# Router logits from raw rows and centred, scaled router weights in a two-layer decoder trunk

## The chip, the cores and the metric

The kernel runs on one core of one Trainium2 chip. The metric is device microseconds (us) of one execution; the value compared is the median over several executions.

## The reference

The trunk has two layers on x of 512 tokens by 1024 features, float32. Each layer is

```
x <- LN(alpha*x + mixer(x));   x <- LN(alpha*x + MoE(x))
```

with alpha = sqrt(2). Layer 0's mixer has mLSTM and retention heads, layer 1's is dilated attention. The MoE has 32 experts with 256 hidden features, and every token uses two of them. What the router does:

```
def layer_norm(x, g, b):
    mu  = mean(x);  var = mean((x - mu)^2)
    return (x - mu) * rsqrt(var + 1e-5) * g + b

def route(h, router_w, router_bias):
    aff = sigmoid(h @ router_w)              # 512 x 32
    sel = aff + router_bias                  # 4 groups of 8 experts
    # group with the largest sum of its two best; the two best inside it
    # gate = aff of the two, divided by their sum
```

With r = rsqrt(var + eps), the logits are h @ W = r * (x - mu) @ (g*W) + b @ W. The subtraction of mu can be moved into the weights: (x - mu) @ V = x @ (V - colmean(V)), where V = g*W. That is the identity that the change uses.

## The kernel before, in words

The 512 tokens are four tiles (t = 0..3) of 128 rows (the 128 partitions). Each engine has a hand-written order of instructions (one Python function per engine), and semaphores join them. The engine blocks begin at these lines: SP L411, POOL (gpsimd) L555, ACT (scalar) L690, DVE (vector) L985, PE (tensor) L1622.

*End of a mixer.* PE accumulates the output projection in PSUM: bank 4c+t holds tile t, half c (512 features) of the 1024. In layer 0 this is `out_and_logits` (L1747), eight blocks of twelve matmuls (`out_tile`, L1719); in layer 1 it is `odd_out` (matmuls at L2099), called in a loop at L2159. A block that completes a tile raises `tile_out`, the last ones raise `unit_done`.

*Add and normalise.* On DVE, `out_norm` (L1227) adds the residual to both halves of a tile (`scalar_tensor_tensor`, L1236), takes statistics (L1225), aggregates them (L1241) and takes the reciprocal root by three Newton steps of small chained instructions (`rsqrt`, L1001), once for tiles 0 to 2 and once for tile 3. L1245 makes the shift, minus mean times r. ACT's `router` (L814) then normalises each row in place (`normalise`, L818), and stores the tile to a table of rows in HBM (`h_rows`, L821).

*Logits.* PE turns each normalised tile with eight 128x128 transposes (`turn_normed`, L1733), ACT and DVE copy the two halves to `ht` (L825, L1255), and when all four are there `logits` (L1741) multiplies them with the scaled router weights: 32 matmuls that the trace shows as 64 records. ACT applies the sigmoid with the bias logits `bwc` (L836), PE turns the result back (L1745). The scaled weights and bias logits come from DVE at L1171 to L1174 and PE at L1671, early in layer 0's mixer.

*Routing.* `route` on DVE (L1272) is a chain of small instructions from `sel` (L1277) to `tok` (L1348), with two short visits to PE (L1867/L1870 counts, L1877 tables). After the logits and again after the tables PE runs `keep_warm(4)` (L1630): matmuls whose results nobody reads.

*Experts.* POOL's `dispatch` (L631) gathers rows of `h_rows` by token number (`gather`, L639). It first waits for all stored rows (`rows_out`, L648) and for `tok` (`tb_ready`, L649). PE turns the gathered rows (L1887), then for each pair q of experts does gate and up (L1899), residual (L1919) and down (L1927). Weights pass through three slots; SP reloads a slot when `gu_done` says that pair q-3 has read it.

*SP's order around the change* (L515 to L528 and L536 to L547): some weights of pairs 0 to 2 are loaded during the mixer. When `unit_done` says that the output projection is complete, SP issues the last six megabyte-sized loads of the preload (L449; in layer 1 four at L449 and two at L454). Behind them in SP's queue is `load_extra` (L436): it waits for `rows_out`, since its first target `wgx` (L440, two loads of 1 MB) lies over the tile `h`; then it waits for the third gather and loads `wdx` (L443).

## Time and profile before

| | us |
|---|---|
| median of three executions | 1171.73 |
| lowest, highest | 1168.15, 1175.6 |
| profiled execution, from first to last instruction (span) | 1169.4 |
| PE busy, share of the span | 1073.6, 92% |

The profile states no other time of its own execution than its span, so the span is the base of all sums on the trace, and the median lies 2.3 us above it. Engines are PE (TensorE matmuls), PEld (its weight loads), DVE (VectorE), ACT (ScalarE), POOL (GpSimd) and SP (its queue is written SPq). L818 is line 818. In the rows, `x8` counts instructions merged in one row, `<-` after a bracket names what the engine had waited for, and PEclk 1.00 is a granted TensorE clock of 2.4 GHz, 0.50 one of 1.2 GHz. An execution has two router stages: about 258 to 315 us (layer 0) and 845 to 898 us (layer 1).

### The profile page before, as it was taken

How to read it: one execution, taken by the hardware profiler on the slowest of the kernel's cores; microseconds unless marked ns; L12 is line 12 of the kernel's file. 1: busy time of each engine (PE TensorE's matmuls, PEld its weight loads, DVE VectorE, ACT ScalarE, POOL GpSimd, SP SyncE). 2: the span in 40 equal slices, each digit the busy share in tenths (PEclk: the TensorE clock that was granted, in tenths of full speed). 3: DMA queues.
4: the chain of work that ended last, by engine and by line, in shares of the span. 5: the costliest groups of instructions: out<-in, count | busy, mean ns of one | idle time of the engine just before them, and what ended most of it. 6: DMA issues, size and time to landing. Idle time of an engine off the chain costs nothing.

```text
span 1169.4 us, 14893 instructions
## 1 busy us (share of the span) xinstructions
PE 1073.6 (92%) x5710; PEld 679.7 (58%) x5710; DVE 555.0 (47%) x1319; ACT 291.1 (25%) x506; POOL 116.6 (10%) x163
## 2 busy tenths in 40 slices
PE   7999999998599989997799999999985999899972
PEld 6888888887243333332688988888862333333320
DVE  3863576546633323334845344436466333333337
ACT  3343313132022112212322332323421211121110
POOL 5000000000211111111000000000001111111110
PEclk9999999999899989999999999999997999899987
DMA  8364334287789999996423222221696899999934
GB/s 210 104 136 81 72 73 126 101 348 291 287 321 424 424 423 425 424 423 245 163 72 128 89 72 73 73 72 38 226 389 247 344 423 425 424 424 424 423 130 185
DMA packets 73336, 285.93 MB, mean 245 GB/s; under 512 B 10984, under 2 KB 27384, under 8 KB 47536
## 3 DMA queue, kind: packets, MB, share of 16 engines
q1 hardware_dynamic: 57520, 234.90, 53.2%
q10 hardware_dynamic: 4896, 31.46, 6.5%
q0 software_dynamic: 10848, 18.61, 4.7%
q8 instruction: 46, 0.75, 0.3%
q14 instruction: 26, 0.21, 0.1%
HBM read 281.77 MB, written 23.08 MB: 261 GB/s over the span
## 4 chain that ended last, share of the span: by engine, by line
PE 68%; DMA 16%; DVE 6%; SPq 5%; ACT 3%; issue 1%; ACTq 0%; POOL 0%; POOLq 0%; DVEq 0%
PE bank L2031 14%; PE bank L1696 14%; PE bank L1899 13%; DMA wgu<-in_w_up 11%; PE bank L1927 5%; SPq L449 3%; PE bank L1919 2%; PE bank L2066 2%; DMA y<-y_rows 2%; PE bank L1714 2%; SPq L454 2%; PE bank L1887 2%; PE bank L2099 2%; PE bank L1800 2%; DMA raw<-in_w_in_even 2%; PE bank L1785 1%
## 5 line engine op out<-in xcount | busy, mean ns | idle before, releaser
L1899 PE MATMUL bank<-wgu,xgt 128*64 128x512 f32 x992 | 233.0, 609 | 19.6 <-DMA wgu<-in_w_up 16.2
L1899 PEld LDWEIGHTS bank<-wgu,xgt 128*64 128x64 f32 x992 | 77.5, 140 | 160.7 <-issue 150.6
L998 DVE TENSOR_TENSOR wl<-raw,wh 128x2048 fp32r<-128x2048 f32 x37 | 84.8, 2291 | 129.6 <-ACT wh L702 129.6
L1927 PE MATMUL bank<-wd,htt 128*64 128x512 f32 x496 | 116.9, 598 | 0.0
L702 ACT ACTIVATE wh<-raw 128x2048 fp32r<-128x2048 f32 x37 | 70.7, 1912 | 153.2 <-PE bank L1696 98.5
L1382 DVE TENSOR_TENSOR hh<-sg,bank 128x256 f32<-128x256 f32 x32 | 13.5, 421 | 161.8 <-ACT sg L853 161.8
L1387 DVE COPY yt<-bank 128x512 f32<-128x512 f32 x32 | 22.1, 692 | 138.3 <-PE bank L1927 138.3
L1927 PEld LDWEIGHTS bank<-wd,htt 128*64 128x64 f32 x496 | 33.8, 136 | 79.1 <-issue 79.1
L853 ACT ACTIVATE sg<-bank 128x256 f32<-128x256 f32 x32 | 12.3, 384 | 212.5 <-PE bank L1899 212.5
L2031 PE MATMUL bank<-xt_hi,wh 128*128 128x512 f32 x160 | 63.4, 396 | 0.6 <-DVE qg L1516 0.6
L2031 PE MATMUL bank<-xt_hi,wl 128*128 128x512 f32 x160 | 62.3, 389 | 0.0
L2031 PE MATMUL bank<-xt_lo,wh 128*128 128x512 f32 x160 | 62.3, 389 | 0.0
L845 ACT ACTIVATE xgt<-bank,lnt 128x128 f32<-128x128 f32 x136 | 51.0, 462 | 44.0 <-PE bank L1887 44.0
L1919 PE MATMUL bank<-xs,ident 128*128 128x512 f32 x128 | 60.2, 593 | 0.0
L1696 PE MATMUL bank<-xt_hi,wh 128*128 128x512 f32 x128 | 51.3, 401 | 2.3 <-DVE xt_lo L993 2.3
L1374 DVE TENSOR_SCALAR xgt<-bank,lnt 128x128 f32<-128x128 f32 x136 | 46.5, 405 | 12.4 <-PE bank L1887 12.3
L646 POOL MEMSET xg<- 128x1024 f32 x6 | 5.5, 952 | 454.6 <-PE bank L1745 454.6
L1696 PE MATMUL bank<-xt_hi,wl 128*128 128x512 f32 x128 | 50.6, 395 | 0.0
L1696 PE MATMUL bank<-wh,xt_hi 128*128 128x512 f32 x128 | 50.5, 395 | 0.0
L1696 PE MATMUL bank<-xt_lo,wh 128*128 128x512 f32 x128 | 50.5, 394 | 0.0
L863 ACT ACTIVATE yt<-bank 128x512 f32<-128x512 f32 x32 | 19.1, 597 | 126.0 <-PE bank L1927 115.9
L633 POOL DMA_INDIRECT y_rows<-yt,td x20 | 27.7, 1384 | 227.9 <-ACT yt L863 130.3
(353 smaller groups left out, 1913.6 us busy)
## 6 DMA issues: line engine op xcount, KB each, us to landing
wgu<-in_w_gate SPq DMA_DIRECT2D x62, 1024.0 KB, 21.0
wgu<-in_w_up SPq DMA_DIRECT2D x62, 1024.0 KB, 23.9
wd<-in_w_down SPq DMA_DIRECT2D x36, 1024.0 KB, 25.2
wd<-in_w_down ACTq DMA_DIRECT2D x26, 1024.0 KB, 10.5
raw<-in_w_in_even SPq DMA_DIRECT2D x15, 1024.0 KB, 8.0
raw<-in_w_in_odd SPq DMA_DIRECT2D x28, 512.0 KB, 4.4
y<-y_rows SPq DMA_DIRECT2D x8, 1024.0 KB, 8.9
h<-in_x SPq DMA_DIRECT2D x8, 512.0 KB, 4.8
```

The source lines that it names most:

```text
L449: sp.dma_start(wgu[s][:, b, i, :, :].rearrange("p k f -> p (k f)"), w[l][ds(e, 1)].rearrange("a (p k) f -> p (a k f)", p=P)).then_inc(wgu_ ...
L454: sp.dma_start(wd[s][:, b, :, :].rearrange("p k n -> p (k n)"), w_down[l][ds(e, 1)].rearrange("a (p k) n -> p (a k n)", p=P)).then_inc(wd_ ...
L633: pool.indirect_dma_start(out=y_rows[l], out_offset=bass.IndirectOffsetOnAxis(ap=at, axis=0), in_=yt[par][:, :], in_offset=None, bounds_ch ...
L702: act.activation(wh[slot][:, :, :], raw_of(u, slot)[:, :, :], ACT.Copy).then_inc(w_hi, 1)
L845: ins = act.activation(xgt[:, k, :], bank[0][:, k * P:(k + 1) * P], ACT.Identity, scale=lnt[:, l, 0, k:k + 1], bias=lnt[:, l, 1, k:k + 1])
L998: dve.tensor_tensor(wl[slot][:, :, :], raw_of(u, slot)[:, :, :], wh[slot][:, :, :], ALU.subtract)\
L1374: ins = dve.tensor_scalar(xgt[:, k, :], bank[1][:, (k - 4) * P:(k - 3) * P], lnt[:, l, 0, k:k + 1], lnt[:, l, 1, k:k + 1], ALU.mult, ALU.add)
L1696: ins = pe.matmul(bank[i][:, :], a, b, start=(k == 0 and n == 0), stop=(k == 7 and n == 2))
L1899: ins = pe.matmul(bank[2][B * b:B * (b + 1), :], xgt[:, k, B * b:B * (b + 1)], w, start=(k == 0), stop=(k == KT - 1))
L1919: pe.matmul(bank[5 + n][:, :], ident[:, :], xs[:, n * C:(n + 1) * C], start=True, stop=False)
L1927: ins = pe.matmul(bank[5 + n][B * b:B * (b + 1), :], htt[:, k, B * b:B * (b + 1)], w[:, n * 512:(n + 1) * 512], start=False, stop=(k == 1))
L2031: ins = pe.matmul(bank[i][:, :], a, b, start=(k == 0 and n == 0), stop=(k == 7 and n == 2))
```

## The change

The router no longer reads normalised rows.

- Early in layer 0's mixer DVE makes gain-scaled and bias-scaled copies of the router weights and sums over k (`router_sums`); one PE matmul with a matrix of ones sums over partitions and spreads the result (`router_columns`); DVE subtracts the column means (`centre_router`) and keeps the bias logits `bwb`. PE's `bias_logits` and the four copies to `bwc` go.
- PE turns each *added* tile (`turn_added`) and three of the four turns stand between blocks of the output projection. ACT alone copies all eight halves (`keep_turned`), DVE copies none.
- Per tile, `logit_parts` writes four partial sums in four column groups; ACT copies them; one matmul with `fold` adds them with tokens on partitions. DVE applies r and bias (`logits`), ACT the sigmoid for all tiles. The transpose back goes.
- DVE counts tiles 0, 1 and tiles 2, 3 in pairs; of tile 3 one half is added when it is complete.
- ACT normalises and stores the four tiles after the sigmoid, not before the logits.
- Small loads on POOL share one semaphore, `late_in`; several other semaphores are merged. POOL waits for `raw_ps` instead of `aff_ps` before it clears its gather buffers.

The diff, cut to its core:

```diff
 # SP, load_extra
                 sp.wait_ge(rows_out, 16 * NT * (l + 1))
-                sp.wait_ge(rt_ps, NT * (l + 1))
+                sp.wait_ge(rt_ps, 2 * NT * (l + 1))
 # POOL
-            pool.memset(sel4[:, :, :], 0.0)
+            pool.memset(ones[:, :], 1.0)
...
-                pool.wait_ge(aff_ps, l + 1)
+                pool.wait_ge(raw_ps, NT * (l + 1))
 # ACT, router(l)
                 def normalise(t):
-                    act.wait_ge(stat_ready, 2 * l + (1 if t < 3 else 2))
+                    act.wait_ge(stat_ready, 2 * l + t // 2 + 1)
...
                 def keep_turned(t):
-                    act.wait_ge(rt_ps, NT * l + t + 1)
-                    act.activation(ht[:, 0:4, ...], bank[t][:, :]..., ACT.Copy).then_inc(rt_a, 1)
+                    for half in range(2):
+                        act.wait_ge(rt_ps, 2 * (NT * l + t) + half + 1)
+                        act.activation(ht[:, 4 * half:4 * half + 4, ...],
+                                       bank[4 * half + t][:, :]..., ACT.Copy).then_inc(rt_a, 1)
+
+                def keep_logits(t):
+                    act.wait_ge(lg_ps, NT * l + t + 1)
+                    act.activation(logit_t[:, t, :], bank[t][:, 0:P], ACT.Copy).then_inc(lt_ready, 1)
 
                 act.activation(warm[:, :], one[0:1, 0:1], ACT.Sigmoid)
-                for t in range(3):
-                    normalise(t)
-                keep_turned(0)
-                normalise(3)
-                for t in range(1, NT):
-                    keep_turned(t)
-                act.wait_ge(lg_ps, l + 1)
-                act.activation(afft[:, :], bank[0][:, 0:P], ACT.Sigmoid, bias=bwc[:, l:l + 1])...
+                keep_turned(0)
+                keep_turned(1)
+                keep_turned(2)
+                keep_logits(0)
+                keep_logits(1)
+                keep_turned(3)
+                keep_logits(2)
+                keep_logits(3)
+                act.wait_ge(z_ready, l + 1)
+                act.activation(aff[:, :, :], zl[:, :, :], ACT.Sigmoid).then_inc(aff_ready, 1)
+                for t in range(NT):
+                    normalise(t)
 # DVE, early
+                dve.tensor_reduce(fold[:, :], ident[:, :].rearrange("p (g e) -> p e g", e=E), AX.X, ALU.add)
...
+            def router_sums():
+                dve.wait_ge(late_in, ALL_LATE)
+
+                def scaled_by(dst, l, i, n):
+                    link(dve.tensor_tensor(dst[:, :, :], rw[:, :, :], lnt[:, l, i, :, None]..., ALU.mult))
+                    return dve.tensor_reduce(wsum[:, n, :], dst[:, :, :]..., AX.X, ALU.add)
+
+                link(scaled_by(rwb, 0, 1, 2))
+                link(scaled_by(rwb, 1, 1, 3))
+                link(scaled_by(rwg1, 1, 0, 1))
+                scaled_by(rw, 0, 0, 0).then_inc(rw_sums, 1)
+
+            def centre_router():
+                dve.wait_ge(small_ps, SUMS)
+                dve.tensor_copy(bwb[:, :, :], bank[7][:, 2 * E:4 * E]...)
+                for l, w in enumerate((rw, rwg1)):
+                    ins = dve.scalar_tensor_tensor(w[:, :, :], bank[7][:, None, E * l:E * (l + 1)]...,
+                                                   -1.0 / D, w[:, :, :], ALU.mult, ALU.add)
+                ins.then_inc(rwg_ready, 1)
...
-            dve.wait_ge(bw_ps, 1)
-            for t in range(NT):
-                dve.tensor_copy(bwc[E * t:E * (t + 1), :], bank[5][0:E, 0:2])
-            link(dve.tensor_tensor(rwg1[:, :, :], rw[:, :, :], lnt[:, 1, 0, :, None]..., ALU.mult))
-            dve.tensor_tensor(rw[:, :, :], rw[:, :, :], lnt[:, 0, 0, :, None]..., ALU.mult)...
+            router_sums()
             split_unit(6, 0)
             split_unit(7, 1)
+            centre_router()
             split_unit(8, 0)
 # DVE, out_norm(l); add, scale_of, shift_of and tile_stats are the instructions of before
+                def logits(t):
+                    dve.wait_ge(raw_ps, NT * l + t + 1)
+                    return dve.scalar_tensor_tensor(zl[:, t, :], raw_bank(t)[:, 0:E], rstd[:, t:t + 1],
+                                                    bwb[:, l, :], ALU.mult, ALU.add)
...
-                for t in range(3):
-                    add_and_count(t)
-                scale_of(0, 3)
-                add_and_count(3)
-                scale_of(3, 1)
-                for t in range(NT):
-                    dve.wait_ge(rt_ps, NT * l + t + 1)
-                    dve.tensor_copy(ht[:, 4:8, ...], bank[4 + t][:, :]...).then_inc(rt_d, 1)
+                add_and_count(0)
+                add_and_count(1)
+                scale_of(0)
+                shift_of(0)
+                add_and_count(2)
+                dve.wait_ge(tile_out, 4 * l + 4)
+                link(add(3, l))
+                tile_stats(3, l)
+                dve.wait_ge(unit_done, (U_WOUT2 if l else U_WOUT + 2) + 4)
+                add(3, 1 - l).then_inc(h_added, 1)
+                dve.wait_ge(h_added, NT * (l + 1))
+                link(tile_stats(3, 1 - l))
+                scale_of(2)
+                for t in range(NT):
+                    ins = logits(t)
+                ins.then_inc(z_ready, 1)
+                shift_of(2)
 # DVE, route(l)
-                link(dve.tensor_copy(aff[:, :, :], bank[1][:, 0:P]...))
 # PE
-            def turn_normed(l, t):
-                pe.wait_ge(n_ready, NT * l + t + 1)
+            def turn_added(l, t):
+                pe.wait_ge(h_added, NT * l + t + 1)
                 for k in range(KT):
                     ins = pe.transpose(bank[t + k // 4 * 4][...], h[:, t, k:D:KT], ident[:, :])
-                ins.then_inc(rt_ps, 1)
+                    if k % 4 == 3:
+                        ins.then_inc(rt_ps, 1)
...
+            def logit_parts(l, t):
+                for k in range(KT):
+                    if k % 4 == 0:
+                        pe.wait_ge(rt_a, 2 * (NT * l + t) + k // 4 + 1)
+                    g = slice(E * (k % 4), E * (k % 4 + 1))
+                    ins = pe.matmul(bank[t][g, 0:P], (rwg1 if l else rw)[:, k, :], ht[:, k, t * P:(t + 1) * P],
+                                    start=(k < 4), stop=(k >= 4))
                 ins.then_inc(lg_ps, 1)
+
+            def raw_logits(l, t):
+                pe.wait_ge(lt_ready, NT * l + t + 1)
+                pe.matmul(raw_bank(t)[:, 0:E], logit_t[:, t, :], fold[:, :], ...).then_inc(raw_ps, 1)
+
+            def all_logits(l):
+                pe.wait_ge(rwg_ready, 1)
+                logit_parts(l, 0)
+                logit_parts(l, 1)
+                turn_added(l, 3)
+                logit_parts(l, 2)
+                raw_logits(l, 0)
+                raw_logits(l, 1)
+                logit_parts(l, 3)
+                raw_logits(l, 2)
+                raw_logits(l, 3)
 # PE, out_and_logits(l, ...)
                 tile(2, 0)
+                turn_added(l, 0)
                 tile(2, 1)
+                turn_added(l, 1)
                 tile(3, 0)
+                turn_added(l, 2)
                 tile(3, 1)
-                normed_logits(l)
+                all_logits(l)
 # PE, the loop of layer 1
             for t in range(NT):
-                odd_out(t, 1, range(0 if t else 3, 4))
-                last = odd_out(t, 0, range(2 if t else 3, 4))
+                right = odd_out(t, 1, range(0 if t else 3, 4))
...
+                if t >= 2:
+                    turn_added(1, t - 1)
+                left = odd_out(t, 0, range(2 if t else 3, 4))
...
+                if t == 1:
+                    turn_added(1, 0)
-            normed_logits(1)
+            all_logits(1)
```

## Rows read from the trace of the kernel before

**Rows 1.** The page: GB/s of DMA in 40 slices of 29.2 us.

```profile
GB/s 210 104 136 81 72 73 126 101 348 291 287 321 424 424 423 425 424 423 245 163 72 128 89 72 73 73 72 38 226 389 247 344 423 425 424 424 424 423 130 185
```

**Rows 2.** The chain that ended last, in order of time: start us, us, what.

```profile
66.44 32.87 PE bank L1696 x144
...
258.25 16.33 PE bank L1723 x72
...
282.91 1.98 PE bank L1733 x8
...
288.72 1.99 PE bank L1741 x64
...
307.65 4.38 DMA xg<-h_rows,tok
```

**Rows 3.** Timeline, layer 0's router: start us, us, engine, line, op.

```profile
280.05 1.29 DVE L1236 SCALAR_TENSOR_TENSOR h<-h,bank 128x512 f32<-128x512 f32 x2
...
281.37 1.29 DVE L1225 BATCH_NORM_STATS2 stat<-h 128x6 f32<-128x512 f32 x2
...
281.62 1.24 ACT L818 ACTIVATE h<-h,nmr,rstd 128x1024 f32<-128x1024 f32 x1 [0.44 <-ACT h L818]
...
285.06 0.16 DVE L1245 SCALAR_TENSOR_TENSOR nmr<-mv,rstd 128x1 f32<-128x1 f32 x1
...
290.73 0.37 ACT L836 ACTIVATE afft<-bank,bwc 128x128 f32<-128x128 f32 x1 [2.12 <-PE bank L1741]
...
291.62 0.29 DVE L1277 TENSOR_TENSOR sel<-bank,rb 128x128 f32<-128x128 f32 x1 [3.00 <-PE bank L1745]
...
306.51 0.18 DVE L1348 TENSOR_SCALAR tok<-td 128x31 int32<-128x31 int32 x1
```

**Rows 4.** Timeline, layer 1's router: DVE and PE.

```profile
875.04 0.29 DVE L1277 TENSOR_TENSOR sel<-bank,rb 128x128 f32<-128x128 f32 x1 [3.00 <-PE bank L1745]
...
895.16 1.04 PE L1887 MATMUL bank<-ident,xg 128*128 128x128 f32 x8
```

**Rows 5.** Timeline of SP's queue: start us, us to issue, line, transfer.

```profile
280.04 0.33 SPq L449 DMA_DIRECT2D wgu<-in_w_gate  x1
...
302.73 0.33 SPq L440 DMA_DIRECT2D wgx<-in_w_gate  x1
...
862.09 0.33 SPq L449 DMA_DIRECT2D wgu<-in_w_gate  x1
...
886.11 0.33 SPq L440 DMA_DIRECT2D wgx<-in_w_gate  x1
```

**Rows 6.** DMA from 282 to 302 us; q1 is SP's queue, q10 ACT's.

```profile
q1 hardware_dynamic: 821, 6.06, 75.0%
q10 hardware_dynamic: 575, 2.10, 25.8%
```

**Rows 7.** DMA from 287 to 289 us, all the six loads still outstanding.

```profile
q1 hardware_dynamic: 80, 0.52, 63.7%
q10 hardware_dynamic: 80, 0.31, 37.4%
```

**Rows 8.** Gathers at 307.7 and 346.7 us, us to landing.

```profile
DMA to landing us min/median/max: 4.4/4.4/4.4
...
DMA to landing us min/median/max: 11.3/11.3/11.3
```

**Rows 9.** PE timeline: keep_warm and the end of its wait, layer 0.

```profile
305.84 5.91 PE L1630 MATMUL bank<-dist,ident 128*128 128x512 f32 x8
312.07 1.16 PE L1887 MATMUL bank<-ident,xg 128*128 128x128 f32 x8 [0.32 <-DMA xg<-h_rows,tok]
```

**Rows 10.** Windows: from:to, length, busy PE PEld DVE ACT POOL, PEclk, DMA, GB/s.

```profile
427.00:428.00 1.00, 0.12 (x2) 0.12 (x4) 0.18 (x1) 0.00 (x0) 0.05 (x1) 0.50 1.07 451
```

**Rows 11.** The chain, layer 0's experts.

```profile
427.88 9.72 PE bank L1899 x32
...
444.36 6.87 PE bank L1899 x32
```

More of the change, by code:

```diff
@@ L118, in trunk @@
         xs = spare.take("xs", [P, D], f32)
+        router_z = Zone(12 * KB, 4 * KB)
+        logit_t = router_z.take("logit_t", [P, NT, P], f32)
+        rwb = router_z.take("rwb", [P, KT, E], f32)
+        wsum = router_z.take("wsum", [P, 4, E], f32)
         low = Zone(BASE - 4 * KB, KB)
@@ L123, in trunk @@
         lnt = low.take("lnt", [P, 2, 2, KT], f32)
-        bwc = low.take("bwc", [P, 2], f32)
         lnx = low.take("lnx", [P, 2, KT], f32)
@@ L145, in trunk @@
         rwg1 = Zone(const.at + KB, KB).take("rwg1", [P, KT, E], f32)
-        sel4 = const.take("sel4", [4, NH, P], f32)
+        router_z = Zone(const.at, KB)
+        ones = router_z.take("ones", [P, P], f32)
+        bwb = router_z.take("bwb", [P, 2, E], f32)
+        fold = router_z.take("fold", [P, E], f32)
+        const.at += 2 * KB
         cwr = Zone(const.at, 4 * KB).take("cwr", [5, D], f32)
@@ L250, in trunk @@
         aff = z.take("aff", [P, NT, E], f32)
-        afft = z.take("afft", [P, P], f32)
+        zl = z.take("zl", [P, NT, E], f32)
         gs = z.take("gs", [P, NT, 8], f32)
@@ L355, in trunk @@
         near_ready = sem("distances_ready")
-        s2_ready, sb_ready, nm_ready, p_ready = (sem(s) for s in
-            ("odd_scores", "odd_biased", "odd_neg_max", "odd_weights"))
+        s2_ready, nm_ready, p_ready = (sem(s) for s in ("odd_scores", "odd_neg_max", "odd_weights"))
         t_ready, pta, ptd, o2_ready = (sem(s) for s in
@@ L380, in turned, with raw_bank @@
             return bank[b][:, k % 2 * 256:(k % 2 + 1) * 256]
+        def raw_bank(t):
+            return bank[0 if t == 3 else 4 + t]
         def wait_ln(eng, t):
@@ L1227, in out_norm @@
             def out_norm(l):
-                def add_and_count(t):
-                    if t < 3:
-                        dve.wait_ge(tile_out, 3 * l + t + 1)
-                    else:
-                        dve.wait_ge(unit_done, (U_WOUT2 if l else U_WOUT + 2) + 4)
-                    for c in range(2):
-                        hs = h[:, t, c * C:(c + 1) * C]
-                        ins = dve.scalar_tensor_tensor(hs, hs, ALPHA, bank[4 * c + t][:, :], ALU.mult, ALU.add)
-                    link(ins)
-                    for s in range(2):
-                        ins = tile_stats(t, s)
-                    link(ins)
-                    link(dve.bn_aggr(mv[:, t, :], stat[:, 2 * t:2 * t + 2, :]))
@@ new lines, in add_and_count @@
+                def add_and_count(t):
+                    dve.wait_ge(tile_out, 4 * l + t + 1)
+                    add(t, 0)
+                    add(t, 1).then_inc(h_added, 1)
+                    dve.wait_ge(h_added, NT * l + t + 1)
+                    tile_stats(t, 0)
+                    link(tile_stats(t, 1))
+                add_and_count(0)
[4 more added lines that the diff above has]
+                dve.wait_ge(tile_out, 4 * l + 4)
@@ L1274, in route @@
                 link(dve.memset(gs[:, :, :], -BIG))
-                dve.wait_ge(rw_in, 32)
-                dve.wait_ge(aff_ps, l + 1)
-                link(dve.tensor_tensor(sel[:, :, :], bank[1][:, 0:P].rearrange("p (t e) -> p t e", e=E), rb[:, None, :].to_broadcast([P, NT, E]), ALU.add))
+                dve.wait_ge(late_in, ALL_LATE)
+                dve.wait_ge(aff_ready, l + 1)
+                link(dve.tensor_tensor(sel[:, :, :], aff[:, :, :], rb[:, None, :].to_broadcast([P, NT, E]), ALU.add))
                 for t in range(NT):
@@ L1664, in u_cols, with router_columns @@
                     ins = pe.transpose(bank[4][:, 64 * t:64 * t + 64], rows[:, t * P:(t + 1) * P], ident[0:64, 0:64])
-                ins.then_inc(uc_ps, 1)
-            def bias_logits():
-                pe.wait_ge(rw_in, 32)
-                pe.wait_ge(lnt_in, 4 * 16)
-                for k in range(KT):
-                    ins = pe.matmul(bank[5][0:E, 0:2], rw[:, k, :], lnt[:, :, 1, k], start=(k == 0), stop=(k == KT - 1))
-                ins.then_inc(bw_ps, 1)
+                ins.then_inc(small_ps, 1)
+            def router_columns():
+                pe.wait_ge(rw_sums, 1)
+                pe.matmul(bank[7][:, 0:4 * E], ones[:, :], wsum[:, :, :].rearrange("p n e -> p (n e)"),
+                          start=True, stop=True).then_inc(small_ps, 1)
             def even_part(u, tiles):
@@ new lines, in raw_logits @@
+            def raw_logits(l, t):
+                pe.wait_ge(lt_ready, NT * l + t + 1)
+                pe.matmul(raw_bank(t)[:, 0:E], logit_t[:, t, :], fold[:, :], start=True, stop=True)\
+                  .then_inc(raw_ps, 1)
+            def all_logits(l):
[9 more added lines that the diff above has]
+                raw_logits(l, 3)
@@ L1758, in out_and_logits @@
                 tile(2, 0)
+                turn_added(l, 0)
                 tile(2, 1)
+                turn_added(l, 1)
                 tile(3, 0)
+                turn_added(l, 2)
                 tile(3, 1)
-                normed_logits(l)
-            def normed_logits(l):
-                pe.wait_ge(rwg_ready, 1)
-                for t in range(NT):
-                    turn_normed(l, t)
-                logits(l)
+                all_logits(l)
             def scores(n):
```

103 lines of the change are left out of this document (50 added, 53 removed).

## The prediction

> **What bounds the kernel now.** I read the chain that ended last first, because the busy shares mix stages. Through layer 0's mixer it is PE alone: 144 matmuls in one piece, no other engine between them [rows 2]; the reader is to see that DVE, ACT and POOL have slack there. In the experts it is DMA: the memory moves 424 GB/s in slice after slice, from about 350 us to 530 us, and again in layer 1 [rows 1]. Such a stream starts when pair 0 has been multiplied, since only then SP may reload a slot, and it ends after its bytes. So what moves the start of pair 0 moves the end of the layer by the same amount. Between mixer and pair 0 lies the router: 280.0 us (258.25 + 16.33 for 72 matmuls, 0.227 each, and 24 more) to 312.07, the turn of the first gathered rows, where PE had waited 0.32 us for the gather [rows 2, 9]. In layer 1 it is 862.06 to 895.16, and there the turn shows no wait: PE was busy with keep_warm until then [rows 4].
>
> Then I read the timeline for the pieces, and SP's queue beside it. Two things must be done before a gather can start: `tok` is written and all rows are stored. `tok` is ready at 306.69, and the gather goes out at 307.65, 0.96 later [rows 2, 3]. The rows are stored at 302.7: that is the moment at which SP, which waits for them, issues `wgx` [rows 5]. The margin is 4.0 us. In layer 1 `tok` comes at 890.1 (875.04 plus the 15.1 from `sel` to `tok` of layer 0 [rows 3, 4]) and the rows at 886.1 [rows 5]: again 4.0.
>
> **Early part.** PE loses eight small matmuls and gets one of 128 columns: by the router's own small ones, 1.99 us for 32 [rows 2], 0.5 goes and 0.1 to 0.4 comes. I take -0.3. DVE gets ten instructions of at most 256 elements and loses four tiny ones. A 512-element one takes 0.65 (two in 1.29 [rows 3]), so at most 6.5 us in three places, likeliest 4. They lie beside PE's unbroken run and cost nothing; without the cover they would cost these 4. The one semaphore for all small loads makes early waits stricter, but POOL issues them together at the start of this mixer, before its other work, and the first to wait is `router_sums`, behind three chunks of the projection: 0, and a few us at most if one were late.
>
> **Turning ahead.** Three turns of eight transposes go between blocks of the output projection. A turn took 1.98 in the chain of before but 1.16 at 312.07 with its drain [rows 2, 9]; inside PE's dense run I take the faster, 1.1. The projection ends 3 x 1.1 = 3.3 us later: 283.3 and 865.4. The tiles are added in time, since DVE adds a tile in 1.29 and counts it in 1.29 [rows 3] and has at least one block of 2.72 for it.
>
> **The chain behind the projection.** Half a tile to add (0.65) and to count (0.65), one link (0.05); aggregation and root took 2.4 (281.37 + 1.29 to 285.06 [rows 3]) and get 0.2 for a second aggregation; four `logits`, no row of before has them, at 0.2 by the 0.18 of `tok`'s 31 elements (0.16 to 0.29 each by the rows there); sigmoid 0.37 and 0.1 of waits [rows 3]: 5.3 us. `sel` comes at 283.3 + 5.3 = 288.6 in place of 291.62, and at 870.7 in place of 875.04 [rows 3, 4]. PE's branch is ready before that: two `logit_parts` (0.5 each by 1.99 for four tiles [rows 2]), the last turn 1.1 to 2.0, ACT's half copy 0.6 (half of L818's 1.24), parts 0.5, copy 0.37, fold 0.1 to 0.4: 3.7 to 4.9. So `tok` would come 3.0 us earlier in layer 0 and 4.3 in layer 1, at 303.7 and 885.8. All of before's normalising (1.24 a tile), DVE's copies and the transpose back are out of this chain.
>
> **What takes their place.** Nothing was free about the row stores. SP's six last preload transfers wait for the end of the projection, so they too start 3.3 us later. Before, they and the four stores of 512 KB were in flight together: from 282 to 302 q1 moved 6.06 MB and q10 2.10 MB, nearly all there was, and the rows landed as both ended, 22.7 us after SP's issue (280.04 to 302.73), 24.0 in layer 1 (862.09 to 886.11) [rows 5, 6]. The two queues gave one packet for one: 80 and 80 in 287 to 289, 0.52 and 0.31 MB [rows 7]. Now the stores come behind the sigmoid: ACT takes about 1.65 per tile (1.24 and the issue), so they go out at 289.9 to 294.8 instead of 281.2 to 286.7. By then more than half of the weights are still to come, the stores get about a third of the bytes, and the DMA engines have no gap: the whole ends when its bytes are through, 3.3 us later than before. `rows_out` is at 302.73 + 3.3 = 306.0; since the stores now finish last of all, which in layer 0 they did not, I add 1.0 there: 307.0. Layer 1: 889.4. Both are behind `tok` now, by 3.3 and 3.6 us. The gather goes out 0.96 later: 307.95 (before 307.65), and 890.35.
>
> The Trainium skill's page "DMA: Bandwidth & Descriptors", section "Queues, rings and completion order", says that a DMA engine goes round its queue rows packet by packet; the trace agrees (80 and 80 packets). If a queue were instead served until empty, the rows would come sooner or later by up to 5 us, and the sum would move by the same.
>
> **The gather itself.** SP issues 2 MB of `wgx` at the same `rows_out`, and POOL needs 0.96 longer, so the gather is behind it. Before, `wgx` had 4.9 us of lead and the gather landed in 4.4; in the saturated stream a gather lands in 11.3 [rows 8]. Bounds: +0 and, since only 2.1 MB are ahead (5 us at 424 GB/s [rows 1], 1 to 1.5 of them gone before the gather's first packet), +3.5. The row nearest to this, 4.4, had half of `wgx` beside it, the 11.3 a full stream; I take the middle, +1.8. Pair 0's turn starts at 307.95 + 4.4 + 1.8 = 314.15 (+2.1 on 312.07). In layer 1 with the same landing it starts at 890.35 + 6.2 = 896.55 (+1.4 on 895.16).
>
> **PE's clock.** keep_warm(4) starts with the tables, 3.0 us earlier, and ends at 308.8 (311.75 before [rows 9]), 891 in layer 1. PE then sits idle for some 5.4 us in each layer. After 3.8 us of waiting the granted clock was 0.50, the 1.2 GHz level [rows 10], and the gate and up of that pair took 9.72 where 6.87 is usual [rows 11]: 2.85 lost. The turn loses 0.9 (1.98 against 1.1). Bounds per layer: 0 and 3.75. I take the middle, 1.9: the turn's 0.9 and 1.0 of 2.85, since the turn has been work already and the clock may hold in one of the layers.
>
> The page "TensorE: Matmul & The Clock Gate", section "Part 4: PE-mode transpose", says that transposes don't count as busy for the gate. By that rule the turn wouldn't help the clock back, and the price would be the whole 3.75 a layer, 3.7 more in the sum; no row of before shows such a turn alone.
>
> **The sum.** -0.3 + 2.1 + 1.4 + 2 x 1.9 = +7.0. The trace spans 1169.4 us, the median of the runs is 2.3 above: 1169.4 + 2.3 + 7 = 1178.7.
>
> **Rivals.**
> 1. *The rows are not late; `tok` sets the gather.* The stores would need half the bytes or more: then 2.1 MB at 0.21 MB/us from about 292 are in by 302, before `tok` at 303.7. For it: stores are small and ACT's queue is its own. Against: a third in every window, one packet for one. It decides if `rows_out` is earlier than `tok`. Price: -3.0 - 4.3 - 0.3 = -7.6, time 1164.1. This is the case that ends faster.
> 2. *The rows are late, but the gather passes `wgx` and the clock holds.* Layer 0 +0.3; layer 1's turn at 890.35 + 4.4 = 894.75, -0.4; early part -0.3: together -0.4, time 1171.3. For it: before, a gather landed in 4.4 with `wgx`'s tail beside it, and gate and up wait for ACT anyway. Against: `wgx` never started with it.
> 3. *All bounds at their upper end*: +3.8 and +3.1, 2 x 3.75, -0.3: +14.1, time 1185.8. For it: the 11.3 of a saturated gather and the 9.72.
> 4. *The change doesn't shorten the chain:* fold and small logits waits cost the 3 us. Then `tok` is where it was and the rows still set the gather: as the forecast.
>
> **How the numbers follow.** Forecast 0.50 (own range 1174 to 1184), rival 1 0.13, rival 2 0.25, rival 3 0.12. About what a measurement of this kernel can tell from no change is 1%, 11.7 us. Faster by over that needs more than any case gives: 0.03. Slower: rival 3 and the forecast's upper tail: 0.18. The rest 0.79. The range, 1165 to 1187, takes in rivals 2 and 3 and the nearer part of rival 1.
>
> **What would show it.** In the profile after: three turns inside the projection at about 1.1 each, its end at 283.3; `sel` 5.3 us behind it; SP's `wgx` issued at about 307 and 889; POOL's wait in front of the first gather ended by the stored rows and not by `tok`; a landing of about 6 us; PEclk 0.50 at the first gate and up, which then takes over 8 us; everything behind shifted rigidly. I am wrong if `wgx` is issued before `tok`, if gate and up of pair 0 still takes 7.1, or if the saturated stream of layer 0 does not shift with pair 0.

## The result, and the profile after

| | before | after |
|---|---|---|
| median of five runs | 1170.38 | 1180.91 |
| lowest, highest | 1168.15, 1175.6 | 1180.3, 1180.92 |
| profiled span | 1169.4 | 1179.1 |

The ratio is 1.0079, 95% interval 1.0059 to 1.0098: slower by 0.8% (the two medians alone would give 0.9%), which is inside the 1% named as "same", and 2.2 us above the predicted 1178.7. The rest of this section finds the 9.7 us between the spans.

The chain that ended last, of the kernel after (start us, us, what), layer 0's router, to compare with [rows 2]:

```profile
257.96 13.61 PE bank L1769 x60
271.57 0.89 PE bank L1779 x8
272.46 2.76 PE bank L1769 x12
275.22 0.88 PE bank L1779 x8
...
278.86 0.88 PE bank L1779 x8
279.74 2.75 PE bank L1769 x12
...
293.88 12.60 DMA h_rows<-h
...
307.40 7.57 DMA xg<-h_rows,tok
```

Three turns (L1779) stand between the blocks of the projection (L1769), 0.88 us each. Then the chain leaves PE, DVE and ACT altogether: for 12.6 us it is the last row store. In [rows 2] there is no store in the chain. The projection now ends at 282.5, 2.5 us later than at 280.0.

The timeline of DVE after (start us, us, line, op, out and in, what it waited for), beside `sel` and `tok` of [rows 3]:

```profile
286.47 0.93 DVE L1278 SCALAR_TENSOR_TENSOR zl<-bank,rstd,bwb 128x32 f32<-128x32 f32 x4
...
287.87 0.29 DVE L1326 TENSOR_TENSOR sel<-aff,rb 128x128 f32<-128x128 f32 x1 [0.37 <-ACT aff L850]
...
302.74 0.18 DVE L1396 TENSOR_SCALAR tok<-td 128x31 int32<-128x31 int32 x1
```

The change does what it was said to: `sel` comes at 287.87 in place of 291.62, 3.75 us earlier, and `tok` at 302.92 in place of 306.69. Nobody uses that. SP's queue and POOL's, of the same kernel:

```profile
282.53 0.33 SPq L457 DMA_DIRECT2D wgu<-in_w_gate  x1
...
306.50 0.33 SPq L448 DMA_DIRECT2D wgx<-in_w_gate  x1
...
871.00 0.33 SPq L457 DMA_DIRECT2D wgu<-in_w_gate  x1
...
895.10 0.33 SPq L448 DMA_DIRECT2D wgx<-in_w_gate  x1
```

```profile
307.40 1.09 POOL L645 DMA_INDIRECT xg<-h_rows,tok  x1 [17.50 <-DMA h_rows<-h]
...
895.91 1.03 POOL L645 DMA_INDIRECT xg<-h_rows,tok  x1 [17.54 <-DMA h_rows<-h]
```

The rows are stored at 306.50 (302.73 in [rows 5]) and 895.10, 3.6 us behind `tok` in layer 0; before they were 4.0 ahead of it. POOL's bracket says it outright: the wait in front of the gather was ended by the stores. And the gather comes 0.9 us behind `wgx`'s 2 MB. PE's timeline and four windows (from:to, length, busy PE PEld DVE ACT POOL, PEclk, DMA, GB/s) show the price of that, against [rows 9]:

```profile
302.06 5.86 PE L1678 MATMUL bank<-dist,ident 128*128 128x512 f32 x8
315.01 1.97 PE L1946 MATMUL bank<-ident,xg 128*128 128x128 f32 x8 [7.09 <-DMA xg<-h_rows,tok]
318.68 9.47 PE L1958 MATMUL bank<-wgu,xgt 128*64 128x512 f32 x32 [1.70 <-ACT xgt L861]
```

```profile
308.00:315.00 7.00, 0.00 (x0) 0.00 (x0) 0.00 (x0) 0.00 (x0) 2.49 (x3) 0.88 0.94 386
315.00:317.00 2.00, 1.97 (x8) 1.57 (x8) 0.00 (x0) 0.00 (x0) 0.00 (x0) 0.50 0.13 47
319.00:323.00 4.00, 4.00 (x11) 1.08 (x9) 1.82 (x2) 0.89 (x1) 0.99 (x1) 0.50 0.46 195
324.00:328.00 4.00, 4.00 (x20) 1.23 (x16) 0.00 (x0) 0.00 (x0) 0.00 (x0) 1.00 0.10 35
```

PE stands for 7.09 us. The granted clock falls to 0.50, 1.2 GHz, before the gathered rows are there; the turn takes 1.97 instead of 1.16, gate and up 9.47 instead of 7.09, and from 324 the clock is back. (That the wait and the usual gate and up are both 7.09 is chance.)

The account, by the end of the first gate and up of each layer:

| step, us against before | layer 0 | layer 1 (behind layer 0's shift of 6.1) |
|---|---|---|
| rows stored | +3.8 | +2.9 |
| gather issued | -0.25 | -1.3 |
| issue to the turn's start: 4.4 and 4.1 before (layer 1: PE kept busy past it) | +3.2 | +3.5 |
| turn starts | +2.9 | +2.2 |
| turn | +0.8 | +0.9 |
| gate and up | +2.4 | +1.7 |
| gate and up ends | +6.1 | +4.8 |

Behind layer 0's pair 0 the weight stream moves rigidly: SP's last reload of the layer goes out at 505.41 instead of 499.45, and the experts' outputs are read back from 555.66 instead of 549.71, both +6.0. Layer 1's first long run of matmuls begins at 604.52 instead of 598.35, +6.2. That this is again so near 6.1 is chance. PE's timeline, first before, then after, between the two:

```profile
561.35 1.99 PE L1971 MATMUL bank<-y,dga 128*128 128x512 f32 x4 [1.89 <-DMA y<-y_rows]
...
578.41 2.04 PE L1982 MATMUL bank<-ident,h 128*128 128x128 f32 x16 [1.23 <-ACT h L889]
```

```profile
565.49 1.99 PE L2030 MATMUL bank<-y,dga 128*128 128x512 f32 x4 [0.45 <-DMA y<-y_rows]
...
583.05 3.56 PE L2041 MATMUL bank<-ident,h 128*128 128x128 f32 x16 [2.72 <-ACT h L905]
```

Before waited 1.89 us for one tile of the outputs where after waited 0.45, which takes 1.3 us off the shift; then 16 transposes took 3.56 us for 2.04, at a granted clock of 0.50 from 583 to 586, which puts 1.5 back on. Neither has to do with the router, so a difference between two single traces is good to some 1.5 us behind this place. With layer 1's 4.8 the shift is +11 at 916; 1.3 of it is given back by the end of the span, again by the clock: the layer's last gate and up took 7.09 us in this trace (at 1126.01) and 8.78 in that of before (at 1114.61).

### The profile page after: what moved, and what is told of

Same layout as the page of the kernel before. It is cut to its first block, busy times and chain, and to the rows that moved or that the text cites. A ratio compares the mean times of both kernels' runs of the same rounds, so it can differ in the third digit from the quotient of the medians.

```text
span 1179.1 us, 14908 instructions
## 1 busy us (share of the span) xinstructions
PE 1077.7 (91%) x5710; PEld 679.9 (58%) x5710; DVE 554.3 (47%) x1323; ACT 297.3 (25%) x522; POOL 115.0 (10%) x162
## 4 chain that ended last, share of the span: by engine, by line
PE 68%; DMA 18%; SPq 5%; DVE 4%; ACT 2%; issue 1%; ACTq 0%; POOL 0%; POOLq 0%; DVEq 0%
PE bank L2090 14%; PE bank L1742 14%; PE bank L1958 13%; DMA wgu<-in_w_up 11%; PE bank L1986 5%; SPq L457 3%; PE bank L1978 2%; DMA h_rows<-h 2%; PE bank L2125 2%; PE bank L2158 2%; PE bank L1769 2%; PE bank L1760 2%; PE bank L1946 2%; SPq L462 2%; PE bank L1859 2%; DMA raw<-in_w_in_even 2%
## 5 line engine op out<-in xcount | busy, mean ns | idle before, releaser
L1958 PE MATMUL bank<-wgu,xgt 128*64 128x512 f32 x992 | 236.1, 616 | 19.1 <-DMA wgu<-in_w_up 15.7
L2090 PE MATMUL bank<-xt_hi,wl 128*128 128x512 f32 x160 | 62.3, 389 | 0.0
L1946 PEld LDWEIGHTS bank<-ident,xg 128*128 128x128 f32 x272 | 34.3, 196 | 42.5 <-issue 26.0
L1946 PE MATMUL bank<-ident,xg 128*128 128x128 f32 x272 | 41.1, 297 | 14.9 <-DMA xg<-h_rows,tok 14.9
```

The costliest lines, as they stand in the source:

```text
L1946: ins = pe.transpose(bank[k // 4][:, (k % 4) * P:(k % 4 + 1) * P], xg[s][:, k:D:KT], ident[:, :])
L1958: ins = pe.matmul(bank[2][B * b:B * (b + 1), :], xgt[:, k, B * b:B * (b + 1)], w, start=(k == 0), stop=(k == KT - 1))
L2090: ins = pe.matmul(bank[i][:, :], a, b, start=(k == 0 and n == 0), stop=(k == 7 and n == 2))
```

## Experiments

Theory A, the forecast's: the stores end behind `tok`, they set the gather and put `wgx` ahead of it, and PE's long wait costs clock. Its rivals: the transfer order is harmless and only the turns' 2.5 us count (B); the late stores or the late `wgx` cost something by themselves, whatever the chain does (C). Each time below is a median; the ratio is to the kernel before, timed in the same job, with its 95% interval. Before lay between 1170.4 and 1172.1 in those jobs, so a difference of two medians here is good to a microsecond or two.

| kernel | edit on the kernel after, unless said | us | ratio |
|---|---|---|---|
| e1 | `wgx` behind the third gather | 1173.24 | 1.0016 (1.0001 to 1.0030) |
| e2 | ten instead of four keep-warm rounds | 1178.79 | 1.0068 (1.0053 to 1.0084) |
| e3 | stores ahead of the last six loads | 1174.64 | 1.0035 (1.0023 to 1.0048) |
| e4 | two tiles normalised and stored early | 1172.53 | 1.0007 (0.9994 to 1.0021) |
| e5 | PE kept busy to gate and up | 1174.47 | 1.0016 (1.0003 to 1.0028) |
| e6 | before, stores behind the sigmoid | 1171.99 | 1.0010 (0.9994 to 1.0027) |
| e7 | e4 and e1 together | 1160.66 | 0.9911 (0.9892 to 0.9929) |
| e8 | e7, three tiles early | 1161.37 | 0.9915 (0.9897 to 0.9932) |
| e9 | all turns behind the projection | 1175.23 | 1.0021 (1.0007 to 1.0034) |
| e10 | before, `wgx` behind the third gather | 1171.89 | 1.0000 (0.9986 to 1.0015) |
| e11 | e7, all turns behind the projection | 1166.20 | 0.9948 (0.9933 to 0.9963) |

### e1: `wgx` behind the gathers

```diff
 # SP, load_extra
                 sp.wait_ge(rt_ps, 2 * NT * (l + 1))
+                sp.wait_ge(xg_in[l][2], 16)
```

(The wait that stood between `wgx` and `wdx` moves up to here.)

> The changed kernel, but SP issues the two wgx loads only when the third gather of the layer has landed. Theory (the gather is slow because 2 MB of wgx are issued beside it): the first gather of layer 0 lands in 3.5 to 4.5 us in place of 7.57, in layer 1 likewise in place of 7.55, the turn of its rows starts 3 to 4 us earlier in each layer, at about 311.5 in layer 0; if PE's idle time of then some 4 us still costs the clock, the kernel takes about 1174, if the clock holds about 1168. Rival (the gather is slow for another reason, as that the rows have just been written, or the loss is PE's): landing stays at 7.5 and the time at 1181.

It took 1173.24, 7.7 us off. The gather goes out at 307.78, 0.4 later than in the kernel after, but its rows are there 4.15 us later instead of 7.6; in layer 1 3.9 (892.73 to 896.62). So the landing was lost to `wgx`, which A had said and B denies. The clock is still lost: PE's timeline of e1, the second line layer 1's:

```profile
315.61 8.48 PE L1958 MATMUL bank<-wgu,xgt 128*64 128x512 f32 x32 [1.70 <-ACT xgt L861]
...
899.49 10.08 PE L1958 MATMUL bank<-wgu,xgt 128*64 128x512 f32 x32 [1.70 <-ACT xgt L861]
```

### e2 and e5: the clock

```diff
 # PE, behind the tables
-                keep_warm(4)
+                keep_warm(10)     # e2; 12 in e5
 # e5 alone, PE, experts
                 turn(0, 0)
+                keep_warm(2)
```

> The changed kernel with ten filler matmuls in place of four behind the tables, so that PE is busy until about 313.3 of the 315.0 at which the gathered rows come (901.8 of 903.5 in layer 1). Theory (the idle time costs the granted clock): PEclk is 1.00 at the turn, the turn takes 1.1 in place of 1.99 and the first gate and up 7.1 in place of 9.47 (layer 1: 8.78), together 5.9 us less: about 1175. Rival (the clock falls whatever PE does there, or those matmuls are slow for want of operands): 9.47 stays, 1181.

> The changed kernel with twelve filler matmuls behind the tables (four before) and two more between the turn of the first gathered rows and the first gate and up, so that PE never stands still for more than about 1 us there. Theory (idle time in the last 10 us before gate and up costs the clock; with ten fillers 2.3 us before the turn and 1.7 behind it were left, and gate and up still took 9.3 and 9.4): the first gate and up takes 7.1 in both layers, the turn 1.1, 5 to 6 us less than the changed kernel: about 1175.5. Rival (something else makes that block slow, as its operands or its banks): it takes over 8.5 with PE busy all the way, 1179.

e2 gained only 2.1 us, between the 1175 expected and the rival's 1181. PE's timeline and windows of e2 show why:

```profile
302.66 10.43 PE L1678 MATMUL bank<-dist,ident 128*128 128x512 f32 x20
315.41 1.43 PE L1946 MATMUL bank<-ident,xg 128*128 128x128 f32 x8 [2.31 <-DMA xg<-h_rows,tok]
318.54 9.27 PE L1958 MATMUL bank<-wgu,xgt 128*64 128x512 f32 x32 [1.70 <-ACT xgt L861]
```

```profile
313.00:315.00 2.00, 0.10 (x1) 0.00 (x0) 0.00 (x0) 0.00 (x0) 0.00 (x0) 1.00 1.00 402
315.00:317.00 2.00, 1.43 (x8) 1.03 (x8) 0.05 (x1) 0.07 (x1) 0.00 (x0) 0.79 0.33 123
317.00:321.00 4.00, 2.46 (x6) 0.85 (x8) 3.67 (x6) 2.72 (x5) 0.00 (x0) 0.50 0.63 242
```

The gap of 2.31 us passed at full clock, and the clock fell during the turn and the 1.70 us wait behind it. Filling one gap saved the turn, not gate and up. e5 closes both:

```profile
302.23 12.22 PE L1678 MATMUL bank<-dist,ident 128*128 128x512 f32 x24
314.94 1.16 PE L1946 MATMUL bank<-ident,xg 128*128 128x128 f32 x8 [0.49 <-DMA xg<-h_rows,tok]
315.94 1.88 PE L1678 MATMUL bank<-dist,ident 128*128 128x512 f32 x4
317.80 7.09 PE L1958 MATMUL bank<-wgu,xgt 128*64 128x512 f32 x32
```

The turn starts where it did in the kernel after (315.01), and gate and up takes the usual 7.09 in both layers. The time is 1174.47. So the clock's price is 6.4 us (1180.91 - 1174.47): two layers of turn and gate and up come to 0.8 + 2.4 and 0.9 + 1.7 = 5.8 by the rows.

The page "TensorE: Matmul & The Clock Gate" of the Trainium skill, section "Part 4: PE-mode transpose", holds that transposes don't count as busy. e2, where the clock falls across a turn of eight transposes, would fit that, but the 1.70 us of idling behind the turn are in the same stretch. The trace of the kernel before speaks against it. PE's timeline and two windows of before, layer 0's router:

```profile
282.91 4.93 PE L1733 MATMUL bank<-ident,h 128*128 128x128 f32 x24 [0.45 <-ACT h L818]
```

```profile
284.00:285.00 1.00, 1.00 (x7) 0.92 (x6) 0.83 (x6) 0.60 (x2) 0.00 (x0) 0.50 1.07 344
...
287.00:288.00 1.00, 0.84 (x8) 0.65 (x6) 0.43 (x2) 0.96 (x2) 0.00 (x0) 1.00 1.01 410
```

From 282.91 to 287.84 PE ran nothing but transposes (the trace calls them MATMUL). The granted clock was 0.50 from 283.0 to 286.3 and back at 1.00 from 286.5, before they ended. Here transposes alone brought the clock back.

### e3 and e4: the stores in time

```diff
 # e3, SP, ahead of the last loads of the preload; in layer 1 with 2 * 16 * NT
+            sp.wait_ge(rows_out, 16 * NT)
             load_gate_up(0, 1, (2, 3))
 # e4, ACT, router
                 keep_turned(0)
+                normalise(0)
                 keep_turned(1)
+                normalise(1)
                 keep_turned(2)
...
-                for t in range(NT):
+                for t in range(2, NT):
                     normalise(t)
```

> The changed kernel, but SP holds the last six preload transfers of each layer back until the four row stores have landed. Theory (the stores are late because they share the DMA engines with 6.3 MB of preload): SP sees the rows stored at about 297 to 298 in layer 0 in place of 306.5, the table of tokens (302.9) then ends the wait for the gather, which goes out at about 303.8 in place of 307.4. But it now stands beside the preload and wgx, so that it lands in 8 to 11 us: turn at 312 to 315, the kernel at 1175 to 1181. Rival (the stores are slow by themselves): 306 stays, and with the preload pushed back the kernel is slower than 1185.

> The changed kernel, but ACT normalises and stores tiles 0 and 1 right behind the copies of their turned halves, while the output projection runs and the DMA engines idle (273 to 283 us); tiles 2 and 3 stay behind the sigmoid. Theory (the sum of bytes behind SP's preload sets when the rows are stored): 1.05 MB fewer there, rows stored at about 302 to 303 in place of 306.5, so close to the table of tokens; gather out at 304, landing in 6 to 7 us, turn at 310 to 311 and PE idle for 3 us only, so that the clock may hold: 1167 to 1174. Rival (bytes don't matter, the last store alone does, since it is issued at the same time as now): rows at 306, 1181.

Both bring the rows in ahead of `tok`. POOL's timeline, first line e3's, then e4's:

```profile
305.36 1.10 POOL L647 DMA_INDIRECT xg<-h_rows,tok  x1 [13.93 <-DVE tok L1398]
```

```profile
304.18 1.10 POOL L645 DMA_INDIRECT xg<-h_rows,tok  x1 [13.92 <-DVE tok L1398]
```

The releaser is `tok` now, and the gather goes out 2.0 and 3.2 us earlier than in the kernel after. It lands slowly all the same: in e3 the six held-back loads are beside it, and PE waits 4.41 us for it; in e4 it is `wgx`, issued at 301.84 just ahead, and the rows take 6.2 us in layer 0 (to 310.41) and 8.1 in layer 1 (887.59 to 895.65). Gate and up takes 8.4 to 9.5 in both kernels. So a gather in time is not enough: the queue ahead of it must be empty too, and PE's wait short. Stores in time alone recover 6.3 us (e3, a little better than its 1175 to 1181) and 8.4 (e4), and end no better than before.

### e7, e8: both cures together

```diff
 # e7: the edits of e1 and e4; e8 beside them, ACT, router
                 keep_turned(2)
+                normalise(2)
                 keep_logits(0)
...
 # e8, DVE, out_norm: tile 2's deviation and shift by themselves
+                scale_of(2, 1)
+                shift_of(2, 1)
...
```

> The changed kernel with tiles 0 and 1 stored during the projection and wgx issued behind the third gather. Theory: rows stored at 301.8, so the table of tokens (about 303) sends the gather at 304; alone on the DMA engines it lands in 3.5 to 4.5 in place of 6.2, at 308; PE idles for 0 to 0.5 us behind its fillers, the clock holds, gate and up takes 7.1 in both layers. Against two tiles stored early alone (1172.5): 2 us of landing and 2 us of clock a layer: 1164 to 1166. Rival (the two cures do not add, one hides the other): 1171 to 1173.

> As with two tiles early and wgx behind the gathers, but tile 2 is scaled by itself and stored ahead of the sigmoid as well; ACT's third normalisation delays its copies of logits by about 0.6 us. Theory: the rows were no longer the last with two tiles, so nothing more is won and up to 0.6 us a layer is lost: 1164 to 1167, not below the two-tile kernel by more than 0.5. Rival (rows still decide with two): 2 to 3 us below the two-tile kernel.

e7 took 1160.66, 20.3 us less than the kernel after and 0.9% less than before (interval 0.7 to 1.1%). POOL's timeline, PE's, and a window of e7:

```profile
304.10 1.09 POOL L645 DMA_INDIRECT xg<-h_rows,tok  x1 [13.93 <-DVE tok L1398]
```

```profile
302.29 5.24 PE L1680 MATMUL bank<-dist,ident 128*128 128x512 f32 x8
308.56 1.16 PE L1948 MATMUL bank<-ident,xg 128*128 128x128 f32 x8 [1.04 <-DMA xg<-h_rows,tok]
311.42 7.09 PE L1960 MATMUL bank<-wgu,xgt 128*64 128x512 f32 x32 [1.70 <-ACT xgt L863]
```

```profile
309.00:312.00 3.00, 1.30 (x11) 0.88 (x11) 2.17 (x5) 2.16 (x5) 0.00 (x0) 1.00 0.54 119
```

Gather 3.3 us earlier than in the kernel after, landing 4.5, an idle gap of 1.04 through which the clock holds. The cures are worth more together (20.3) than one by one (7.7 + 8.4 = 16.1): each alone still leaves a gap that costs clock, both together leave none that does. I had expected 1164 to 1166, with 2 us of landing and 2 of clock a layer against e4; by the rows it was 1.8 and 1.3 in layer 0 but 4.1 and 2.4 in layer 1, where e4's landing of 8.1 came down to 4.0.

In layer 0 the first gate and up ends at 318.5, 3.5 earlier than before; in layer 1 at 895.1, 9.9 earlier. Of that, 3.5 is layer 0's shift. Another 1.4 arises ahead of layer 1's long run, which begins at 593.49 (598.35 before): 1.1 of it is the shorter wait for the experts' outputs shown in the section on the result. And 4.9 is the shortening of layer 1's chain, 7.6 behind the projection less 2.7 for the turns in it. A third tile stored early (e8) adds nothing, since `tok` sets the gather already.

### e6 and e10: the two moves on the kernel before

```diff
 # e6, ACT, router of the kernel before
                 def normalise(t):
...
-                    act.dma_start(h_rows[l][t * P:(t + 1) * P, :], h[:, t, :]).then_inc(rows_out, 16)
...
                 act.activation(afft[:, :], bank[0][:, 0:P], ACT.Sigmoid, ...)
+                for t in range(NT):
+                    store(t)
 # e10, SP, load_extra of the kernel before
                 sp.wait_ge(rt_ps, NT * (l + 1))
+                sp.wait_ge(xg_in[l][2], 16)
```

> The kernel before, with its row normalisation where it was, but the four row stores issued behind the sigmoid, as the change has them. Theory (the loss comes of SP's preload starting later, the table of tokens coming earlier and wgx meeting the gather, and of the stores finishing last only in so far): the same bytes are through at the same time, rows stored 1 to 2 us later than 302.7, still ahead of the table at 306.7; the gather goes out as before and lands up to 2 us later since wgx has less lead: 1171 to 1175. Rival (the place of the stores alone is the loss): 1179 to 1181.

> The kernel before with wgx issued behind the third gather, as a control for the best kernel. Theory (wgx only hurts where it starts together with the gather): in layer 0 the first gather lands in 4.1 in place of 4.4, in layer 1 it is hidden behind the fillers: 1170.5 to 1171.5, no change that can be measured; so the 10 us between the best kernel and the kernel before belong to the shorter chain. Rival (wgx behind the gathers is worth some us by itself, through the transfers of the experts): 1167 to 1169.

Neither can be told from before in its time. In e6 the gather still waits for `tok`, by POOL's timeline, and the rows are there well ahead of it, by SP's:

```profile
310.06 1.09 POOL L639 DMA_INDIRECT xg<-h_rows,tok  x1 [13.39 <-DVE tok L1352]
```

```profile
280.07 0.33 SPq L449 DMA_DIRECT2D wgu<-in_w_gate  x1
...
303.78 0.33 SPq L440 DMA_DIRECT2D wgx<-in_w_gate  x1
```

With the loads issued when they were before (280.07 for 280.04), the late stores alone put the rows off by 1.05 us, into a margin of 4.0. That strikes C: late stores and a late `wgx` by themselves cost at most 0.3% (the upper ends of the intervals of e6 and e10), where the kernel after loses 0.8%. In the kernel after 2.5 us of turns come on top: 302.73 + 1.05 + 2.5 = 306.3, measured 306.50.

In e6's profiled execution the gather is 2.4 us late all the same, for another reason. ACT no longer pauses for the store issues between its first three normalisations, PE has turned three tiles early, then waits, and the clock falls inside the router. PE's timeline of e6:

```profile
286.58 1.97 PE L1737 MATMUL bank<-ident,h 128*128 128x128 f32 x8 [1.90 <-ACT h L818]
289.43 3.64 PE L1745 MATMUL bank<-ht,rw 128*32 128x128 f32 x64 [0.88 <-DVE ht L1259]
```

The logits took 3.64 instead of the 1.99 of [rows 2]. Of those 2.4 us 2.2 are there at the end of layer 1's projection (864.25 for 862.09), 1.1 are left at its turn (896.23 for 895.16) and none in the span (1168.6) or the median. Where the rest went I can't say; a shift of layer 0 is not always carried whole, then.

### e9 and e11: what turning ahead is worth

```diff
 # PE, out_and_logits; likewise in layer 1
                 tile(2, 0)
-                turn_added(l, 0)
                 tile(2, 1)
-                turn_added(l, 1)
                 tile(3, 0)
-                turn_added(l, 2)
                 tile(3, 1)
+                for t in range(3):
+                    turn_added(l, t)
```

> The changed kernel with the three turns put back behind the output projection (the rest of the change stays). The projection ends 2.6 us earlier (3 x 0.88), so SP's last preload starts that much earlier. Theory (the moment of the preload's start and the sum of bytes set the stored rows): rows stored at 304 in place of 306.5, while sel comes within 1 us of where it is, since PE has the same work to do up to the last logits; gather out 2.5 us earlier in each layer, the rest as in the changed kernel: 1175 to 1178. Rival (turning ahead is what shortens the router's chain): sel 2 to 3 us later, rows too: 1181 to 1184.

> The best kernel so far (tiles 0 and 1 stored early, wgx behind the gathers, 1160.7) with the three turns put back behind the projection. Tiles 0 and 1 can then be normalised only behind their turns, at 281 to 285 us, so their stores meet the preload, which itself starts 2.6 us earlier. Theory (bytes behind the preload's start): 8.4 MB from 282 on, rows stored at about 302 to 303, as the table of tokens: 1160 to 1163. Rival (turning ahead is needed for the gain): over 1165.

The same edit goes both ways. On the kernel after (e9) it gains 5.7 us: the projection and with it SP's loads come 2.2 us earlier (280.35), the rows 1.9 (304.56), the gather 1.95. Of the 5.7 us 1.0 lies outside both routers: the 16 transposes at the start of layer 1 took 2.06 us here and 3.56 in the kernel after. POOL's row of e9:

```profile
305.45 1.37 POOL L645 DMA_INDIRECT xg<-h_rows,tok  x1 [15.04 <-DMA h_rows<-h]
```

`sel` moves by only 0.5 (288.39). On e7 (e11) it loses 5.5: there the chain sets the gather, the last turns and the copies stand behind ACT's two early normalisations, `sel` slips from 288.14 to 290.18 and the gather from 304.10 to 306.15; in layer 1 the gather slips by 2.1 more. The other 1.4 of the 5.5 us I have not traced. I had expected e11 between 1160 and 1163; it missed, and the rival's "over 1165" holds, because I had read e9's half microsecond of `sel` as the price of the turns, in a kernel whose ACT has no normalisation inside the chain. With the transfers as the bound, turning ahead is a loss; with the chain as the bound, it is the part that makes the gain.

## Why the prediction was right, and where its sizes were off

The forecast was the first case, and its mechanism is shown in the trace and by the runs. That the time came within 2.2 us is in part luck: 1178.7 stood on a median of 1171.73 from three executions of the kernel before, and five give 1170.38, from which the rise is 10.5. The better measure is the rise of the span, 9.7 for a forecast 7.0. Step by step:

- *Early part, -0.3.* It fits, since the projection's last 72 matmuls begin at 257.96 instead of 258.25, but it isn't shown: e10, which has the early part of before, ends its projection 0.3 later than before itself (280.33 for 280.04).
- *Turning ahead, +3.3.* Right in place, too large: 0.88 a turn, not 1.1. 1.16 was a turn up to the end of its last transpose; in PE's unbroken run the next matmul starts 0.88 after the turn's first. The projection ended 2.5 later in layer 0 (282.5, not 283.3) and at 871.0 in layer 1, 2.8 behind layer 0's shift.
- *The chain behind it, 5.3 us.* Measured 5.34 (282.53 to 287.87), with the four `logits` at 0.93 for my 0.8. `sel` came 3.75 earlier instead of 3.0, by the turns' error alone, and in layer 1 4.8 earlier behind layer 0's shift (876.35), instead of 4.3.
- *Rows behind `tok`.* Right: 306.50 for 307.0, and 3.6 us behind `tok` for 3.3. e3 and e4, with the stores in time, turn the releaser into `tok`. The forecast had two queues sharing packet for packet. DMA queues of the kernel after from 293 to 295 us (packets, MB, share):

```profile
q1 hardware_dynamic: 67, 0.54, 68.3%
q10 hardware_dynamic: 65, 0.27, 32.3%
```

  67 and 65 packets, 0.54 and 0.27 MB: a third of the bytes, as taken. What I hadn't foreseen is the end. From 303 to 305 the weights are through (q1 0.04 MB) and q10 alone moves 0.62 MB, so the stores do finish last, with the engines no longer full.
- *Landing, +1.8 between 0 and +3.5.* Mis-sized: +3.2 in layer 0, and 7.6 from issue to turn in layer 1. e1 takes the 2 MB away and the rows are there after 4.15 and 3.9 us. The middle of two bounds was not a reading: 0.9 us behind a 2 MB issue nearly the whole upper bound is paid. The two rows from [rows 8] were not equally near: 4.4 was measured with `wgx` already 4.9 us under way.
- *Clock, 1.9 a layer between 0 and 3.75.* Mis-sized: 3.2 and 2.6 by the rows, 6.4 for both by e5. I had hoped that the clock would hold in one of the layers; it held in neither. The full 3.75 wasn't paid since gate and up recovered part way (clock 1.00 from 324). The forecast said that no row of before shows transposes without other work; the trace of before has them, at 282.91, and the clock came back during them.
- *Rigid shift of what follows.* Right through layer 0's weight stream (+6.1, then +6.0). The +6.2 at layer 1's long run is luck, a loss of 1.5 and a gain of 1.3 that cancel.

The sum was +7.0; the spans say +9.7. Against the forecast the landings took 1.4 us more in each layer and the clock 1.3 and 0.7 more; the gathers went out 0.55 earlier in each; 1.3 came back at the end; and the -0.3 of the early part, which I had added to starts that were counted from the projection, was already in the starts measured here: 2.8 + 2.0 - 1.1 - 1.3 + 0.3 = 2.7. Rival 3's prices were nearer than the middles I took, and 1180.9 lies between the forecast's 1178.7 and its 1185.8.

Rival 1, `tok` sets the gather, is not this kernel, but its estimate of -7.6 is what e7 makes real once the stores are early and `wgx` is out of the way: -10.6 against the median of before in the same job. The 3 us more are 1.3 for turns that cost less than forecast, 1.4 from between the layers, and the rest is within the noise of two medians. Rival 2, the gather passes `wgx` and the clock holds, fell on both counts. Rival 4 fell: the chain was shortened by 3.75.

The layer 1 account stays the looser: with gaps of 2.3 to 4.7 us in front of the turn, the turns of e1, e2, e3 and e4 in both layers took 1.16 to 1.97 and gate and up 8.4 to 10.1, and no order in them by the gap's length was found.

## What to carry to other kernels

When a chain is shortened, ask which of the waits at its end comes next, by how many microseconds, and whether the same change makes that one later: here a margin of 4.0 us was spent from both sides, and 3.75 us of gain became a loss of 10. A large transfer released by the same event as a small, urgent one should be put behind it (7.7 us here; nothing to be measured in e10, where the large one had been under way for 4.9 us when the small one was issued). An idle gap of PE in front of dense work can be paid twice, once as the gap and once in the clock. Fillers that leave gaps may gain little: e2's left 2.31 and 1.70 us and saved 2.1 us, e5's closed both and saved 6.4.

## What the runs showed of the hardware that I had not expected

- The granted clock was lost over gaps of 2.31 and 1.70 us with a turn of 1.43 between (e2), and of 3.05 and 1.70 (e1, layer 1: gate and up 10.08), and held over 1.04 and 1.70 (e7). Turn and gate and up together took 11.24 us in e1's layer 1 and 11.44 behind the 7.09 us gap of the kernel after: in e1 the turn had still run at full clock (1.16), and the low stretch fell wholly on gate and up.
- The router of the kernel before loses its clock too. In its own trace the clock fell at 283.0, after gaps of 1.31 and 0.45 us with a turn of 1.14 between, and came back at 286.5 while PE ran only transposes. It cost nothing there: `sel` stands 11.58 us behind the projection, and 11.59 in e10, where the clock held. In e6 it fell after gaps of 1.31 and 1.90 us with transposes between, and the 64 small matmuls took 3.64 us for 1.95.
- A gather's landing, from issue to the turn: 3.5 to 4.5 us with no weight load beside it (e1, e7, e8), 7.5 to 8.1 when `wgx` was issued 0.8 to 1.5 us ahead (after, e9, layer 1 of e4), 6.2 at 2.3 us ahead (layer 0 of e4), 4.4 at 4.9 (before), against 11.3 in the full stream [rows 8].
- Eight transposes in the middle of dense matmuls take 0.88 us, alone at full clock 1.16, at the low clock 1.97.
